# Grouped attention with its probabilities turned in 32x32 blocks by VectorE and transfers, and two PSUM banks in turn

**Trace summary.** One profiled execution on the slowest core, in us unless ns is written; L12 is line 12 of the kernel. 1 busy time (PEld: TensorE's weight loads), 2 busy tenths in 40 slices (PEclk: granted clock), 3 DMA queues, 4 the chain that ended last, 5 costly groups with the idle time before them and its releaser, 6 DMA issues.

```text
span 3005.4 us, 37026 instructions
## 1 busy us (share of the span) xinstructions
PE 2962.6 (99%) x13268; PEld 2442.0 (81%) x13268; DVE 1837.5 (61%) x2461; ACT 1521.0 (51%) x2028; POOL 507.6 (17%) x1001
## 2 busy tenths in 40 slices
PE   8999999999999999999999999999999999999998
PEld 6888888888888778778888888888888887787887
DVE  6536655555465776876545555555556668786555
ACT  6535444444344566755434344445445547785433
POOL 0003302112033310013203021122321244010210
PEclk9999999999999999999999999999999999999999
DMA  7546666666667655556666666667776666666774
GB/s 259 169 153 210 211 198 191 211 194 211 195 209 225 207 172 164 158 169 211 203 199 205 198 207 197 200 199 229 232 212 187 189 203 195 193 207 203 243 253 155
DMA packets 330364, 603.21 MB, mean 201 GB/s; under 512 B 33376, under 2 KB 58336, under 8 KB 329440
## 3 DMA queue, kind: packets, MB, share of 16 engines
q1 hardware_dynamic: 293392, 541.13, 57.8%
q0 software_dynamic: 36240, 59.05, 6.1%
q10 hardware_dynamic: 576, 0.94, 0.1%
HBM read 561.15 MB, written 10.49 MB: 190 GB/s over the span
## 4 chain that ended last, share of the span: by engine, by line
PE 87%; DVE 6%; ACT 5%; issue 2%; DMA 1%; ACTq 0%; DVEq 0%
PE acc L1874 27%; PE acc L1876 27%; PE acc L1875 27%; ACT whi L972 2%; DVE wlo L1298 1%; DVE wlo L1303 1%; PE sd L1936 1%; PE sd L1956 1%; ACT prob L1209 1%; PE tp L1892 1%; PE tp L2037 1%; ACT qk L1217 0%; PE sd L1942 0%; PE tp L2027 0%; DMA raw<-in_w_mem_kv 0%
## 5 line engine op out<-in xcount | busy, mean ns | idle before, releaser
L1874 PE MATMUL acc<-whi,set_hi 128*128 128x512 f32 x4080 | 1610.3, 395 | 18.1 <-DVE wlo L1303 12.4
L1876 PE MATMUL acc<-whi,set_lo 128*128 128x512 f32 x4080 | 1591.0, 390 | 0.0
L1875 PE MATMUL acc<-wlo,set_hi 128*128 128x512 f32 x4080 | 1590.3, 390 | 0.0
L1303 DVE TENSOR_TENSOR wlo<-raw,whi 128x1024 fp32r<-128x1024 f32 x944 | 1135.6, 1221 | 704.3 <-ACT whi L972 702.4
L972 ACT ACTIVATE whi<-raw 128x1024 fp32r<-128x1024 f32 x944 | 980.5, 1058 | 871.5 <-PE acc L1876 700.1
L1874 PEld LDWEIGHTS acc<-whi,set_hi 128*128 128x128 f32 x4080 | 767.1, 188 | 192.4 <-DVE wlo L1303 19.5
L1876 PEld LDWEIGHTS acc<-whi,set_lo 128*128 128x128 f32 x4080 | 766.7, 188 | 161.6
L1875 PEld LDWEIGHTS acc<-wlo,set_hi 128*128 128x128 f32 x4080 | 767.1, 188 | 157.1 <-issue 1.9
L939 POOL DMA_DIRECT2D u<-u x704 | 344.1, 497 | 1564.8 <-DVE u L1426 1374.6
L1298 DVE SCALAR_TENSOR_TENSOR wlo<-raw,par,whi 128x512 fp32r<-128x512 f32 x160 | 111.6, 747 | 47.1 <-ACT whi L975 46.3
L975 ACT ACTIVATE whi<-raw,par 128x512 fp32r<-128x512 f32 x160 | 104.3, 715 | 22.7 <-PE acc L1876 11.1
(11 more groups left out here) (250 smaller groups left out, 1321.0 us busy)
## 6 DMA issues: line engine op xcount, KB each, us to landing
raw<-in_w_ff SPq DMA_DIRECT2D x512, 512.0 KB, 4.5
raw<-in_w_in SPq DMA_DIRECT2D x248, 512.0 KB, 4.4
raw<-in_w_out SPq DMA_DIRECT2D x96, 512.0 KB, 4.2
u<-u POOLq DMA_DIRECT2D x704, 32.0 KB, 4.3
raw<-in_w_mem_kv SPq DMA_DIRECT2D x32, 512.0 KB, 4.7
raw<-in_w_proj_a SPq DMA_DIRECT2D x32, 512.0 KB, 4.2
raw<-in_w_proj_b SPq DMA_DIRECT2D x32, 512.0 KB, 6.1
raw<-in_w_kv SPq DMA_DIRECT2D x48, 256.0 KB, 3.4
```

The lines of the kernel that those rows point to most:

```text
L1303: V.tensor_tensor(wlo[:, c], raw[:, c], whi[:, c].bitcast(f32), ALU.subtract).then_inc(w_lo, 1)
L1874: T.matmul(o, h[:, tok], whi[:, c], start=first, stop=False)
L1875: T.matmul(o, h[:, tok], wlo[:, c], start=False, stop=False)
L1876: ins = T.matmul(o, l[:, tok], whi[:, c], start=False, stop=last)
```

**Starting point.**

| what | value |
|---|---|
| time, median of 3 | 3008.37 us (3005.05 to 3008.74) |
| the profiled execution's own time; its span | 3007.21 us; 3005.4 us |
| granted TensorE clock, mean | 0.998 |
| PE busy | 2962.6 us (99%) |
| DVE, ACT, POOL busy | 1837.5 us (61%), 1521.0 us (51%), 507.6 us (17%) |
| chain that ended last | PE 87%, DVE 6%, ACT 5%, issue 2%, DMA 1% |
| the eight grouped jobs: first and last score | 2256.5 and 2441.2 us |
| window 2410 to 2436 us: PE, DVE, ACT, POOL busy | 26.00, 16.44, 13.52, 9.84 us |
| one of the 32 KB transfers issued by GpSimd, 2240 to 2500 us, median to landing | 3.4 us |
| ScalarE's copy of the turned probabilities (L1143); two turns of 128x512 by VectorE (L1426) | 1.03 us; 1.30 us |
| product with the values in the last job, from the last slab product ahead of it to the next but one after it | 2455.74 to 2457.91 us |

**Computes.**

```python
def second_block(x, ...):
    xn = rms_norm_2(x, norm_pre_w)
    z = xn @ w_in                                   # in groups of 512 columns
    u_lru, g_lru, q, k, v, g_attn, m_lru, m_attn = split(z)
    ...                                             # h: recurrence over u_lru
    y_a = h * silu(g_lru)
    q, k = partial_rope_2(q), partial_rope_2(k)
    y_b = windowed_gqa(q, k, v, attn_sink) * silu(g_attn)
    merged = sigmoid(m_lru) * (y_a @ w_proj_a) + sigmoid(m_attn) * (y_b @ w_proj_b)
    return x + rms_norm_2(merged @ w_out, norm_post_w)

def windowed_gqa(q, k, v, sink):                    # per head, 256 x 256 scores
    scores = where(mask, q @ k.T * HEAD_DIM ** -0.5, -1e30)
    m = maximum(scores.max(-1), sink)
    e = exp(scores - m)
    p = e / (e.sum(-1) + exp(sink - m))
    return p @ v
```

**Change tried.** The eight transposes of each grouped job, and the copy behind them, go. VectorE turns each 32x32 block of the probabilities by itself (`att_turn`), and GpSimd issues 16 transfers (`att_shuffle`) that put the blocks where the product with the values reads them. That product is moved from slab 6 to slab 10 behind the job's start, the gate product from 9 to 13, and the split from 10 to 14. Since a job now overlaps the next one, odd jobs use the bank `tp`, even jobs `sd`, and the scores wait for the gate product of the job before the last. The turned blocks lie in `lw` (jobs 0 to 3) and `u` (jobs 4 to 7).

```diff
--- before.py
+++ after.py
@@ -184,12 +184,13 @@
 
     def grouped(self, j, p):
 
-        for name, off in (("score", 1), ("pt", 5), ("pv", 6)):
+        for name, off in (("score", 1), ("pv", 10)):
             self.at("pe", p + off, "att_" + name, j)
-        for name, off in (("exp", 4), ("pt", 8), ("hi", 10)):
+        for name, off in (("exp", 4), ("hi", 14)):
             self.at("act", p + off, "att_" + name, j)
-        for name, off in (("smx", 4), ("prob", 5), ("o", 9), ("lo", 10)):
+        for name, off in (("smx", 4), ("prob", 5), ("turn", 5), ("o", 13), ("lo", 14)):
             self.at("dve", p + off, "att_" + name, j)
+        self.at("pool", p + 5, "att_shuffle", j)
 
     def attention(self, j, p):
 
@@ -426,6 +427,7 @@
 
     qs = [sc.group("w_in_2", 0, 2 * D + GW * i, 0) for i in range(4)]
     sc.fed_late(qs[0])
+    sc.info["bank_free"] = sc.tails
     sc.at("pool", S * (qs[0] + 1) + 6, "x_spill", sc.tails)
     for i, g in enumerate(qs):
         sc.epilogue(g, "store", "u", 5, GW * i, late=True)
@@ -556,6 +558,7 @@
         addend = kv[:, LB * UTW + 8 * P:LB * UTW + 8 * P + 2 * TOK]
         w = TB * GW
         gate_blocks = u[:, 0:w], u[:, w:2 * w]
+        prob_blocks = lw, u[:, 0:w]
         rooms = {"u0": (u[:, 0:w], u[:, w:2 * w]), "u1": (u[:, 2 * w:3 * w], u[:, 3 * w:4 * w]),
                  "values": (kv[:, 2 * w:3 * w], kv[:, 5 * w:6 * w]), "kv": (kv[:, 4 * w:5 * w], kv[:, 5 * w:6 * w]),
                  "k": (kv[:, 0:w], mkv[:, 0:w])}
@@ -609,6 +612,9 @@
 
         pair_score, pair_prob = (tp, sd), (prob, prob_b)
 
+        def att_bank(j):
+            return tp if j > B2J and (j - B2J) % 2 else sd
+
         def tail_bank(lent):
 
             if isinstance(lent, tuple):
@@ -641,7 +647,7 @@
         out_of = [sem("group_out0"), sem("group_out1")]
         names = ("tail_tp", "tail_hi", "tail_lo", "shuffled", "heads_tp", "staged", "x_stat", "rstd_ok", "stage_th",
                  "att_in", "att_qk", "att_score", "att_smx", "att_exp", "att_prob", "att_pt", "att_ptc",
-                 "att_pv", "att_o", "gate_tp", "att_hi", "att_lo", "dif_in", "dif_qk", "dif_score",
+                 "att_pv", "att_o", "gate_tp", "prob_tp", "prob_in", "att_hi", "att_lo", "dif_in", "dif_qk", "dif_score",
                  "dif_smx", "dif_exp", "dif_prob", "dif_pt", "dif_ptc", "dif_pv", "dif_o",
                  "norm_square", "norm_sum", "rope_gain", "hgain_in",
                  "mk_norm", "mk_tp", "mk_t", "mq_norm", "q_norm", "k_norm", "rope",
@@ -890,6 +896,18 @@
                     dma(ga[32 * d:32 * (d + 1), :].rearrange("p (q c) -> p q c", q=4),
                         ga_dram[:, c:c + P].rearrange("(q p) c -> p q c", q=4)).then_inc(sm["ga_in"], 16)
 
+            def att_shuffle(j):
+                i = j - B2J
+                if i:
+                    pool.wait_ge(sm["prob_in"], 256 * i)
+                    pool.wait_ge(sm["att_pv"], j)
+                pool.wait_ge(sm["prob_tp"], i + 1)
+                blocks = prob_blocks[i // 4]
+                for q in range(4):
+                    for d in range(4):
+                        dma(qk[32 * d:32 * (d + 1), 256 * q:256 * (q + 1)],
+                            blocks[32 * q:32 * (q + 1), 256 * d:256 * (d + 1)]).then_inc(sm["prob_in"], 16)
+
             def merge_store(i, g):
                 pool.wait_ge(*gout(g))
                 dma(mg_dram[:, 2 * GW * i:2 * GW * (i + 1)], stage_b[:]).then_inc(sm["mg_out"], 16)
@@ -906,6 +924,8 @@
                     .then_inc(sm["mg_in"], 16)
 
             def lru_w(n):
+                if n == 0:
+                    pool.wait_ge(sm["prob_in"], 256 * 4)
                 if n >= 2:
                     pool.wait_ge(sm["gates_pe"], at(n - 1))
                 dst = lw[:, (n % 2) * 4 * P:(n % 2 + 1) * 4 * P].rearrange("p (d k j) -> p d k j", d=2, k=2)
@@ -938,7 +958,7 @@
                             of = of.rearrange("p (n t) -> p n t", t=32)
                         dma(to, of).then_inc(sm["shuffled"], 16)
 
-            steps = dict(shuffle=shuffle, pool_w=pool_w, mem_again=mem_again, x_spill=x_spill, gate_store=gate_store,
+            steps = dict(shuffle=shuffle, att_shuffle=att_shuffle, pool_w=pool_w, mem_again=mem_again, x_spill=x_spill, gate_store=gate_store,
                          gate_load=gate_load, merge_store=merge_store, merge_load=merge_load, lru_w=lru_w,
                          x_back=x_back)
             slabs = sorted(sc.steps["pool"])
@@ -1531,7 +1551,9 @@
 
                 dve.wait_ge(sm["att_score"], at(j + 1))
                 if j:
-                    dve.wait_ge(sm["att_pt"], at(j))
+                    dve.wait_ge(sm["att_pt"], at(min(j, B2J)))
+                if j > B2J:
+                    dve.wait_ge(sm["prob_tp"], j - B2J)
                 mx, nmx, _, _ = stats[0]
                 if j < B2J:
                     dve.wait_ge(sm["mq_norm"], j // (MH // 2) + 1)
@@ -1542,7 +1564,7 @@
                         .then_inc(sm["att_smx"], 1)
                     return
                 pr = prob[:].rearrange("p (r n) -> p r n", r=2)
-                ps = sd[:].rearrange("p (r n) -> p r n", r=2)
+                ps = att_bank(j)[:].rearrange("p (r n) -> p r n", r=2)
                 mk = const[:, CBAND:CBAND + 2 * TOK]
                 for r in range(2):
                     ins = V.scalar_tensor_tensor(out=pr[:, r], in0=ps[:, r], scalar=HD2 ** -0.5, in1=mk,
@@ -1610,8 +1632,19 @@
                 dve.wait_ge(sm["att_pv"], at(j + 1))
                 dve.wait_ge(sm["att_lo"], at(j))
                 dve.wait_ge(sm["ga_in"], 64 * (j - B2J + 1))
-                V.tensor_tensor(in_blocks(ob[:]), in_blocks(sd[:, 0:2 * TOK]),
+                V.tensor_tensor(in_blocks(ob[:]), in_blocks(att_bank(j)[:, 0:2 * TOK]),
                                 ga.rearrange("p (q n t) -> p n q t", q=4, t=32), ALU.mult).then_inc(sm["att_o"], 1)
+
+            def att_turn(j):
+
+                i = j - B2J
+                dve.wait_ge(sm["att_prob"], j + 1)
+                if i:
+                    dve.wait_ge(sm["prob_in"], 256 * i)
+                if i == 4:
+                    dve.wait_ge(sm["ga_out"], 64)
+                o = prob_blocks[i // 4].rearrange("p (d n t) -> p n d t", d=4, t=32)
+                V.transpose(o, prob[:].rearrange("p (n d t) -> p n d t", d=4, t=32)).then_inc(sm["prob_tp"], 1)
 
             def turn_gate(i, g):
 
@@ -1772,7 +1805,7 @@
                          epi_sigm=epi_sigm, epi_proj_a=epi_proj_a, epi_proj_b=epi_proj_b, x_rstd=x_rstd,
                          tail=tail, turn=turn, turn_heads=turn_heads, norm_sum=norm_sum, norm_root=norm_root, norm_scale=norm_scale,
                          norm_rope=norm_rope, rope_gains=rope_gains,
-                         rope2=rope2, att_smx=att_smx, att_prob=att_prob, att_o=att_o, turn_gate=turn_gate, att_lo=att_lo,
+                         rope2=rope2, att_smx=att_smx, att_prob=att_prob, att_o=att_o, turn_gate=turn_gate, att_turn=att_turn, att_lo=att_lo,
                          dif_smx=dif_smx, dif_prob=dif_prob,
                          pool_lo=pool_lo, lru_const=lru_const, conv=conv,
                          lru_square=lru_square, lru=lru, lru_lo=lru_lo,
@@ -1921,8 +1954,10 @@
                     pe.wait_ge(sm["att_qk"], at(j + 1))
                 else:
                     pe.wait_ge(sm["att_lo"], B2J)
-                    if i:
-                        pe.wait_ge(sm["att_o"], i)
+                    if i == 1:
+                        pe.wait_ge(sm["tail_lo"], sc.info["bank_free"])
+                    elif i:
+                        pe.wait_ge(sm["att_o"], i - 1)
                     pe.wait_ge(sm["shuffled"], 256 * (sc.info["queries", i // 2] + 1))
                     pe.wait_ge(sm["shuffled"], 256 * (sc.info["keys"] + 1))
                 for r in range(4):
@@ -1933,7 +1968,7 @@
                         c = TOK * (2 * (i % 2) + r // 2) + P * (r % 2)
                         q = rooms[f"q{i // 2}"][1][:, c:c + P]
                         k = rooms["k"][1][:, TOK * (i // 2):TOK * (i // 2 + 1)]
-                    ins = T.matmul(sd[:, TOK * r:TOK * (r + 1)], q, k, start=True, stop=True)
+                    ins = T.matmul(att_bank(j)[:, TOK * r:TOK * (r + 1)], q, k, start=True, stop=True)
                 ins.then_inc(sm["att_score"], 1)
 
             def att_pt(j):
@@ -1943,9 +1978,13 @@
                 ins.then_inc(sm["att_pt"], 1)
 
             def att_pv(j):
-                pe.wait_ge(sm["att_ptc"], at(j + 1))
+                if j < B2J:
+                    pe.wait_ge(sm["att_ptc"], at(j + 1))
+                else:
+                    pe.wait_ge(sm["prob_in"], 256 * (j - B2J + 1))
                 pe.wait_ge(*gout((sc.info["mem"][j // (MH // 2)] if j < B2J else sc.info["k2"]) + 1))
                 pt = qk[:].rearrange("p (r k q) -> p k r q", r=4, k=2)
+                qt = qk[:].rearrange("p (q r k t) -> p k r q t", q=4, r=4, k=2)
                 if j < B2J:
```

(3 more changed lines are left out.)

**Forecast.** The tensor engine was taken to bound the stretch, always busy at full clock. Four stops of 5.1 us less 7.1 us of removed transposes gave +13.3 us, so 3021.7 us, range 3003 to 3037 us.

**Effect.** The kernel now needs 0.83% more time.

The change made the kernel slower: 3031.64 us (median of 4, 3029.56 to 3035.24) against 3007.51 us (median of 4 runs of the kernel before). The ratio is 1.0083, 95% interval 1.0070 to 1.0096. The profiled execution took 3031.12 us, its span 3029.2 us against 3005.4 us.

A forecast was written before the change was run, and what follows sets the result against it.

The forecast's parts named there:

- The sum: Whole kernel: four stops of TensorE at 5.1 us less 7.1 us of removed transposes, +13.3 us, giving 3021.7 us.
- What bounds the stretch: Stretch of the eight jobs: the tensor engine bounds it, busy in every microsecond, with its granted clock full.
- what leaves TensorE: Eight transposes per job go from TensorE, 0.89 us per job, 7.1 us in eight jobs.
- The main cause: GpSimd's order: late gate product delays next gate load and 16 u/g turn transfers; ScalarE stops weight preparation, TensorE stops 5.1 us.
- The new work: VectorE gains a turn of about 1.3 us per job; the 16 new transfers land before the product asks, no further wait.
- The length of the stops: TensorE in jobs 4 to 7: slabs last until 2462.2 us, next ready near 2467.3 us, 5.1 us per stop.
- the case of no stop: TensorE never stops, as transfers come early enough or prepared slabs last; the 7.1 us are kept: 3001.3 us.
- stops of 9 us: Upper end of the range: TensorE stops for 9 us, or there are waits for the new transfers; range end 3037 us.

**Why the prediction was right in its direction and its cause, and short in its size.**

The forecast was slower, 3021.7 us with a range of 3003 to 3037 us; measured were 3031.64 us. The sum was +13.3 us, the measured difference +24.1 us.

**What bounds the stretch, and what leaves TensorE.** The forecast had TensorE busy throughout and 0.89 us of transposes per job taken off it, 7.1 us in all. This held for the transposes. With the load of the gate moved behind the new transfers, and nothing else altered, the kernel took 3000.41 us, 6.6 us less than the 3007.01 us of the kernel before (95% interval 3.6 to 9.3 us). In the traces the stretch from the first score to the first product behind the jobs is 6.4 us shorter (219.4 and 225.7 us); one new wait of 0.6 us on TensorE, 0.8 us from start to start, makes up the rest of the 7.1 us.

**The main cause.** The forecast said that the gate product, put four slabs later, holds back the load of the next gate, and that the load holds back, in GpSimd's one order, the 16 transfers of the turn of u, for which ScalarE waits and stops preparing weights. This is the main cause of the measured slowdown: ScalarE waited 46.2 us for these transfers in four jobs, and TensorE stopped for 5.58, 5.25, 4.70 and 6.40 us. Moving only that load takes the kernel from 3031.64 to 3000.41 us. Moving only the two products and the banks, without the turn on VectorE and without a new transfer, gives 3034.98 us with four such stops, of 3.97 to 4.90 us.

**The new work.** The forecast gave the turn about 1.3 us and saw no wait for the new transfers. The turn took 1.25 us, and no product with the values waited for the transfers. With all of this work in place and only the load issued later, the kernel is faster than before the change, so the new work is not what costs.

**The length of the stops.** The estimate was 5.1 us each, 20.4 us; they were 21.9 us, 5.5 us in the mean. The estimate was worked out for the last job, which had the longest stop. There the load began 3.6 us behind the start of the gate product, in the other three 1.3 us; the forecast had 1.0 us, from 2449.5 to 2450.5 us.

**The step that failed: a term of the sum left out.** The sum priced a stop at its length. Behind each stop TensorE's granted clock was down to its lower level: products started 0.43 us apart and not 0.23 us, for 7, 12, 7 and 9 products, 7.5 us in all. The forecast gave this no term. In the kernel before, TensorE was busy throughout the eight jobs, so no row of that stretch held it; but the same trace has it elsewhere, at 2609.57 us, where nine products behind a wait of 1.79 us took 1.7 us too much. With other products run in the place of the stops the clock stayed at 1.00 behind three of the four, and the kernel took 3026.08 us, 5.6 us less, though ScalarE waited as long as before; the traces put 3.0 us of that into the eight jobs. Some 0.4 us of the 7.5 us are not the clock: the second product behind a wait starts 0.11 us late at the full clock too.

From start to start the four stops cost 22.5 us, 0.6 us more than the rows of waits add up to. The account of the stretch is then -7.1 + 22.5 + 0.8 + 7.5 = +23.7 us, and between the two traces it is 23.7 us longer (225.7 and 249.5 us).

**The range.** Its lower end was set for the case of no stop, but by the forecast's own sum that case comes to 3001.3 us, below the 3003 us given. Its upper end had room for stops of 9 us. That room, and not a term for the clock, is what held the measured 3031.64 us, and that is luck.

**What to carry to other kernels.**

When a step is moved later, follow every engine's own order for what waits for it: here a load that nobody needed for 14 slabs stood ahead of transfers that were needed at once, and where that one load is issued decided between a gain of 6.6 us and a loss of 24 us. A stop of TensorE costs more than its length if the clock falls in it or behind it: look for a stop in the trace that you have, in another stretch if need be, read the pitch of the products behind it, and add that to the sum.

**What the runs showed of the hardware that was not expected.**

Behind stops of 4.70 to 6.40 us the products of 512 columns ran at 0.43 us for 7 to 12 products (3.2 to 5.2 us), and the longest slow stretch did not follow the longest stop: 12 products behind 5.25 us, 9 behind 6.40 us. With the two products put later, but the transposes left on TensorE, a stop of 3.98 us had 12 slow products behind it, up to the next job's scores. Where TensorE ran other products first, waits of 0.24 and 0.41 us behind them left the clock full, and so did no wait at all; behind a wait of 1.81 us three products went at full pace and then eight at about 0.43 us, so the clock can fall a little behind a stop as well as in it. The length of the wait alone did not decide it: in the kernel before, waits of 1.73 and 1.80 us (2543.58 and 2739.74 us) left the products behind them at full pace, and the one of 1.79 us (2609.57 us) did not.

In the last job GpSimd's load began at 2467.13 us, 2.9 us behind its releaser, 0.2 us behind the end of VectorE's scaling and turn. The Trainium skill (SBUF — State Buffer, "SBUF: two separate sides", the box on the "DVE blocks DMA" trap) says that GpSimd can't write descriptors while VectorE runs in a two-port mode. In the six other jobs the load began 0.6 us behind the end of the gate product, 0.3 us behind the start of the same scalings (2399.93 us with scalings from 2399.66 us), and nothing held it up. In the last job it would by that have begun near 2464.8 us. No run here took VectorE's instructions and the late load apart, so the cause stays open.
